# Attention rows normalized after the values product, one VectorE operation per head for mask, scale and maximum, and later waits for the gate rows

## What was changed

- The maximum: for each head one `tensor_tensor_reduce` reads the scores, scales, adds the mask, writes the result and gives the maximum with the sink logit as its starting value. It takes the place of one masking pass and one reduction over four heads and of the maximum with the sink. The context tile reads a zero stretch of the mask.
- The probabilities are transposed without having been divided. The values product has the transposed probabilities as weights and the values as moving data, head by head, so that its result has the queries on the partitions. VectorE multiplies it by the reciprocal sums on its way out (`orow`), TensorE transposes it (two transposes a unit), and ScalarE copies it to where it was before.
- Of the copies of transposed probabilities, ScalarE makes those of blocks 0 and 2 of a unit, VectorE those of blocks 1 and 3, between and around the two halves of a later unit's front.
- The permutation for the queries' rotation comes at the end of a unit on TensorE.
- VectorE's waits for the gate rows and the tokens stand behind the splitting of a column chunk, not ahead of the loop.

```diff
--- before.py
+++ after.py
@@ -271,6 +271,7 @@
         pT = area(22016, 2, 4 * BANK)
+        orow = area(26112, 2, GRP * HD)
         rp = area(27264, 2, BANK)
...
@@ -412,21 +413,15 @@
             lo, hi = max(t - 1, 0), min(t + 1, LAT // P - 1)
             return [(lo * P, (hi - lo + 1) * P), (TOK, P)], [*range(lo, hi + 1), NT]
 
-        def copy_pT(act, u, n):
-
-            for i, _ in enumerate(unit_keys(units[u][0])[1]):
-                act.wait_ge(pt_pe, n + 1)
-                if u >= 2:
-                    act.wait_ge(pv_pe, u - 1)
-                act.activation(pT[:, u % 2, i * BANK:(i + 1) * BANK], ps[:, 4 + n % 2, :], ACT.Copy).then_inc(pt_cp, 1)
-                n += 1
-            return n
-
-        def copy_o(act, u):
-            t, g = units[u]
-            act.wait_ge(pv_pe, u + 1)
-            act.activation(swT[:, 2 * g:2 * g + 2, t * P:(t + 1) * P],
-                           ps[:, 6, 0:2 * P].rearrange("p (c q) -> p c q", c=2), ACT.Copy).then_inc(pv_cp, 1)
+        first_block = [sum(len(unit_keys(units[v][0])[1]) for v in range(u)) for u in range(len(units) + 1)]
+        copied_by = [(pt_cd if i % 2 else pt_cp) for t, _ in units for i, _ in enumerate(unit_keys(t)[1])]
+
+        def pT_copied(pe, n):
+
+            pe.wait_ge(copied_by[n], sum(c is copied_by[n] for c in copied_by[:n + 1]))
+
+        def pT_place(u, i):
+            return pT[:, u % 2, i * BANK:(i + 1) * BANK], ps[:, 4 + (first_block[u] + i) % 2, :]
 
 
         def parts(*places):
@@ -1117,19 +1112,28 @@
                         at += n
                 mm.then_inc(sc_pe, 1)
 
-            n_pt = 0
+            def o_transposes(u):
+
+                pe.wait_ge(pv_cp, u + 1)
+                pe.wait_ge(sq_rp, min(4 + u + 1, 8))
+                if u:
+                    pe.wait_ge(k_cp, 2 * SKV + u)
+                for c in range(2):
+                    mm = pe.transpose(ps[:, 7, c * P:(c + 1) * P], orow[:, u % 2, c * P:(c + 1) * P], ident)
+                mm.then_inc(k_tr, 1)
+
             scores(0)
             scores(1)
             for u, (t, g) in enumerate(units):
                 _, blocks = unit_keys(t)
-                first = n_pt
+                first = first_block[u]
 
                 def p_transposes(i):
 
                     if i == 0:
-                        pe.wait_ge(sc_n, u + 1)
+                        pe.wait_ge(sc_e, u + 1)
                     if first + i >= 2:
-                        pe.wait_ge(pt_cp, first + i - 1)
+                        pT_copied(pe, first + i - 2)
                     for j in range(GRP):
                         mm = pe.transpose(ps[:, 4 + (first + i) % 2, j * P:(j + 1) * P],
                                           Sbuf[u % 3][:, j * BANK + i * P:j * BANK + (i + 1) * P], ident)
@@ -1139,12 +1143,11 @@
 
                     if i == 0 and u:
                         pe.wait_ge(pv_cp, u)
-                    pe.wait_ge(pt_cp, first + i + 1)
-                    for half in range(2):
-                        lo = half * HD
-                        mm = pe.matmul(ps[lo:lo + HD, 6, 0:2 * P], svr[:, blocks[i], g * HD:(g + 1) * HD],
-                                       pT[:, u % 2, i * BANK:(i + 1) * BANK].rearrange(
-                                           "p (c e q) -> p c e q", c=2, e=2)[:, :, half, :],
+                    pT_copied(pe, first + i)
+                    for j in range(GRP):
+                        mm = pe.matmul(ps[:, 6, j * HD:(j + 1) * HD],
+                                       pT[:, u % 2, i * BANK + j * P:i * BANK + (j + 1) * P],
+                                       svr[:, blocks[i], g * HD:(g + 1) * HD],
                                        start=(i == 0), stop=(i == len(blocks) - 1), skip_group_check=True)
                     if i == len(blocks) - 1:
                         mm.then_inc(pv_pe, 1)
@@ -1154,18 +1157,19 @@
                 p_transposes(0)
                 if len(blocks) > 1:
                     p_transposes(1)
-                if u < 4:
-                    q_permuted(4 + u)
-                else:
-                    if u == 4:
-                        pe.wait_ge(sq_rp, 8)
                 for i in range(len(blocks)):
                     if i + 2 < len(blocks):
                         p_transposes(i + 2)
                     values(i)
-                n_pt += len(blocks)
-
-            pe.wait_ge(pv_cp, len(units))
+                    if i == 0 and u:
+                        o_transposes(u - 1)
+                if u < 4:
+                    if u:
+                        pe.wait_ge(k_cp, 2 * SKV + u)
+                    q_permuted(4 + u)
+
+            o_transposes(len(units) - 1)
+            pe.wait_ge(k_cp, 2 * SKV + len(units))
 
             def merged_transpose(n, b):
 
@@ -1543,14 +1547,26 @@
                     a = act.activation(s, s, ACT.Exp, bias=sf[:, 1, j:j + 1], accum_out=sf[:, 2, j:j + 1])
                 a.then_inc(sc_e, 1)
 
-            n_pt = 0
+            def copy_o(u):
+                t, g = units[u]
+                act.wait_ge(k_tr, SKV + u + 1)
+                act.activation(swT[:, 2 * g:2 * g + 2, t * P:(t + 1) * P],
+                               ps[:, 7, 0:2 * P].rearrange("p (c q) -> p c q", c=2), ACT.Copy).then_inc(k_cp, 1)
+
             softmax_exps(0)
             softmax_exps(1)
             for u in range(len(units)):
-                n_pt = copy_pT(act, u, n_pt)
+                for i in range(0, len(unit_keys(units[u][0])[1]), 2):
+                    act.wait_ge(pt_pe, first_block[u] + i + 1)
+                    if u >= 2:
+                        act.wait_ge(pv_pe, u - 1)
+                    to, src = pT_place(u, i)
+                    act.activation(to, src, ACT.Copy).then_inc(pt_cp, 1)
+                if u:
+                    copy_o(u - 1)
                 if u + 2 < len(units):
                     softmax_exps(u + 2)
-                copy_o(act, u)
+            copy_o(len(units) - 1)
 
 
             def merged_copy(n, b):
@@ -1901,7 +1917,7 @@
                 if k in (7, 9, 11, 13):
                     rope_q((k - 7) // 2)
 
-            def softmax_front(u):
+            def softmax_front(u, heads):
 
                 t, g = units[u]
                 _, blocks = unit_keys(t)
@@ -1910,39 +1926,55 @@
                 sf = soft[:, u % 2]
                 dve.wait_ge(sc_pe, u + 1)
                 if u >= 3:
-                    dve.wait_ge(pt_pe, sum(len(unit_keys(units[v][0])[1]) for v in range(u - 2)))
-                src = ps[:, 0:GRP, 0:nk]
-                if t == 4:
-                    dve.tensor_scalar(S, src, HD ** -0.5, None, ALU.mult).then_inc(sc_m, 1)
-                else:
-                    lo = {0: C_SW + P, 3: C_SW3}.get(t, C_SW)
-                    m = cst[:, lo:lo + nk].unsqueeze(1).to_broadcast([P, GRP, nk])
-                    dve.scalar_tensor_tensor(S, src, HD ** -0.5, m, ALU.mult, ALU.add).then_inc(sc_m, 1)
-                dve.wait_ge(sc_m, u + 1)
-                ch.step(dve.tensor_reduce(sf[:, 0, :], S, AX.X, ALU.max))
-                ch.step(dve.tensor_tensor(sf[:, 0, :], sf[:, 0, :], sink[:, GRP * g:GRP * g + GRP], ALU.max))
-                dve.tensor_tensor(sf[:, 3, :], sink[:, GRP * g:GRP * g + GRP], sf[:, 0, :], ALU.subtract)
-                dve.tensor_scalar(sf[:, 1, :], sf[:, 0, :], -1.0, None, ALU.mult).then_inc(sc_mx, 1)
-
-            def softmax_back(u):
-
-                t, g = units[u]
-                nk = len(unit_keys(t)[1]) * P
+                    dve.wait_ge(pt_pe, first_block[u - 2])
+                lo = {0: C_SW + P, 3: C_SW3, 4: C_SW + P}.get(t, C_SW)
+                for j in heads:
+                    a = dve.tensor_tensor_reduce(S[:, j, :], ps[:, j, 0:nk], cst[:, lo:lo + nk], HD ** -0.5,
+                                                 sink[:, GRP * g + j:GRP * g + j + 1], ALU.add, ALU.max,
+                                                 sf[:, 0, j:j + 1])
+                if GRP - 1 in heads:
+                    a.then_inc(sc_m, 1)
+                    dve.wait_ge(sc_m, u + 1)
+                    dve.tensor_tensor(sf[:, 3, :], sink[:, GRP * g:GRP * g + GRP], sf[:, 0, :], ALU.subtract)
+                    dve.tensor_scalar(sf[:, 1, :], sf[:, 0, :], -1.0, None, ALU.mult).then_inc(sc_mx, 1)
+
+            def softmax_sums(u):
+
                 sf = soft[:, u % 2]
                 dve.wait_ge(sc_e, u + 1)
                 ch.step(dve.tensor_tensor(sf[:, 2, :], sf[:, 2, :], sf[:, 3, :], ALU.add))
                 ch.step(dve.reciprocal(sf[:, 4, :], sf[:, 2, :]))
-                for j in range(GRP):
-                    s = Sbuf[u % 3][:, j * BANK:j * BANK + nk]
-                    a = dve.tensor_scalar(s, s, sf[:, 4, j:j + 1], None, ALU.mult)
-                a.then_inc(sc_n, 1)
-
-            softmax_front(0)
-            softmax_front(1)
+
+            def copy_pT(u, i):
+
+                if i >= len(unit_keys(units[u][0])[1]):
+                    return
```

(36 more changed lines are left out.)

## The program it belongs to

```python
def sink_softmax(score_list, sink):
    m = s_sink                                   # a learned logit of each head
    for sc in score_list:
        m = jnp.maximum(m, jnp.max(sc, axis=-1, keepdims=True))
    ps = [jnp.exp(sc - m) for sc in score_list]
    den = jnp.exp(s_sink - m)
    for p in ps:
        den = den + jnp.sum(p, axis=-1, keepdims=True)
    return [p / den for p in ps]
...
    s_ctx = jnp.einsum('bnqhgd,bkhd->bnhgqk', qb, ckf) * scale
    s_band = jnp.einsum('bnqhgd,bnkhd->bnhgqk', qb, kw) * scale
    s_band = jnp.where(mask[None, :, None, None], s_band, -jnp.inf)
    p_ctx, p_band = sink_softmax([s_ctx, s_band], sink)
    o = jnp.einsum('bnhgqk,bkhd->bnqhgd', p_ctx, cvf) + jnp.einsum('bnhgqk,bnkhd->bnqhgd', p_band, vw)
...
    merged = jax.nn.sigmoid(gate_a) * (o_gla @ w_branch_a) + jax.nn.sigmoid(gate_b) * (o_swa @ w_branch_b)
    x = x + gt1 * (merged @ w_out)
```

## The kernel as it stood

| | |
|---|---|
| median of 3 runs | 3026.3 us (3023.89 to 3026.59) |
| profiled execution | 3024.2 us, span 3022.0 us |
| PE busy | 2845.1 us (94% of the span) |
| DVE busy | 2092.7 us (69%) |
| ACT busy | 1608.1 us (53%) |
| DMA, mean | 227 GB/s |
| chain that ended last | PE 89%, DVE 6%, DMA 2%, ACT 2% |

### Its profile

How to read it: one execution, slowest core, us unless ns; L and a number is a source line. 1 busy time by engine, 2 the same in 40 slices (tenths; PEclk the granted TensorE clock), 3 DMA queues, 4 the chain that set the end, 5 groups by cost and what they waited for, 6 DMA issues and landing times.

```text
span 3022.0 us, 38279 instructions
## 1 busy us (share of the span) xinstructions
PE 2845.1 (94%) x13981; PEld 2104.8 (70%) x13981; DVE 2092.7 (69%) x2303; ACT 1608.1 (53%) x1943; POOL 281.0 (9%) x182
## 2 busy tenths in 40 slices
PE   6999899999789999999989987999999999999993
PEld 4788548898568888888868873666666666666662
DVE  2436655445977666777645555888888888888884
ACT  4345334443664444443433343777777777777773
POOL 0000010000000000000020001111112112211111
PEclk9999999999999999999999997999999999999996
DMA  9812442211013334433352269999999999999994
GB/s 376 288 61 74 139 157 70 89 61 55 1 58 126 118 137 140 143 120 131 129 233 84 69 228 362 401 404 394 389 390 377 381 387 389 388 377 391 389 389 169
DMA packets 160788, 684.79 MB, mean 227 GB/s; under 512 B 13940, under 2 KB 14020, under 8 KB 99004
## 3 DMA queue, kind: packets, MB, share of 16 engines
q1 hardware_dynamic: 147216, 613.45, 53.1%
q0 software_dynamic: 11408, 69.78, 7.3%
q10 hardware_dynamic: 2064, 0.26, 0.1%
HBM read 651.91 MB, written 31.60 MB: 226 GB/s over the span
## 4 chain that ended last, share of the span: by engine, by line
PE 89%; DVE 6%; DMA 2%; ACT 2%; issue 1%; POOL 0%; DVEq 0%; POOLq 0%; ACTq 0%; SPq 0%
PE ps L842 37%; PE ps L1308 23%; PE ps L1335 12%; PE ps L861 4%; PE ps L868 3%; PE ps L1281 1%; DVE ar L1920 1%; DVE soft L1922 1%; PE ps L1011 1%; PE ps L806 1%; DMA ring<-w_mod 1%; PE ps L1245 1%; PE ps L976 1%; DMA ar<-mod_rows 1%; PE ps L1115 1%
## 5 line engine op out<-in xcount | busy, mean ns | idle before, releaser
L842 PE MATMUL ps<-split_weights,split_tokens 128*128 128x512 f32 x5040 | 1162.1, 392 | 19.7 <-DVE split_tokens L470 15.8
L842 PEld LDWEIGHTS ps<-split_weights,split_tokens 128*128 128x128 f32 x5040 | 947.6, 189 | 228.7 <-issue 15.1
L1308 PE MATMUL ps<-split_experts,split_xsT 128*80 128x512 f32 x3072 | 709.8, 393 | 4.8 <-DVE split_experts L2065 4.8
L467 DVE TENSOR_TENSOR split_weights<-ring,split_weights 128x512 fp32r<-128x512 f32 x384 | 265.7, 692 | 550.2 <-ACT split_tokens L464 528.3
L463 ACT ACTIVATE split_weights<-ring 128x512 fp32r<-128x512 f32 x384 | 242.8, 632 | 736.9 <-PE ps L842 611.6
L1308 PEld LDWEIGHTS ps<-split_experts,split_xsT 128*80 128x80 f32 x3072 | 455.5, 148 | 257.3 <-DVE split_experts L2065 5.8
L2065 DVE TENSOR_TENSOR split_experts<-hT,split_experts 128x2048 fp32r<-128x2048 f32 x240 | 548.1, 2289 | 76.5 <-ACT split_experts L1643 76.3
L1643 ACT ACTIVATE split_experts<-hT 128x2048 fp32r<-128x2048 f32 x240 | 460.5, 1920 | 153.7 <-PE ps L1308 114.4
L1335 PE MATMUL ps<-split_experts,split_hidT 128*80 128x512 f32 x1536 | 361.0, 394 | 0.0
L1335 PEld LDWEIGHTS ps<-split_experts,split_hidT 128*80 128x80 f32 x1536 | 225.6, 149 | 121.8
L470 DVE TENSOR_TENSOR split_tokens<-hT,split_tokens 128x640 fp32r<-128x640 f32 x304 | 251.5, 827 | 0.0
(11 more groups left out here) (263 smaller groups left out, 1961.9 us busy)
## 6 DMA issues: line engine op xcount, KB each, us to landing
ring<-w_mod SPq DMA_DIRECT2D x96, 1024.0 KB, 5.3
hT<-w_exp_gate SPq DMA_DIRECT2D x80, 1024.0 KB, 7.1
hT<-w_exp_up SPq DMA_DIRECT2D x80, 1024.0 KB, 7.4
hT<-w_exp_down SPq DMA_DIRECT2D x80, 1024.0 KB, 9.2
ring<-w_in SPq DMA_DIRECT2D x64, 1024.0 KB, 5.3
ring<-w_exp_gate SPq DMA_DIRECT2D x32, 1024.0 KB, 8.3
ring<-w_exp_up SPq DMA_DIRECT2D x32, 1024.0 KB, 10.1
ring<-w_exp_down SPq DMA_DIRECT2D x32, 1024.0 KB, 7.5
```

Source lines behind the costliest of these rows:

```text
L467: a = self.eng.tensor_tensor(spW[:, s, 1, :], raw, spW[:, s, 0, :].bitcast(F32), ALU.subtract)
L842: mm = pe.matmul(ps[:, b, :], spX[:, s, x, b * P:(b + 1) * P], spW[:, s, w, :], start=(k == 0 and x == w), stop=(k == n_k - 1 and x == 1))
L1308: mm = pe.matmul(ps[0:CAP, bank + i, :], xsT[:, x, k, :], spE[:, s, w, col:col + BANK], start=(k == 0 and x == w), stop=(k == KT - 1 and x ...
```

## On the chip

Run time stayed within half a per cent, down by 0.21%.

The changed kernel takes 3018.86 us (median of 8 runs, 3014.54 to 3022.55), the kernel before 3026.23 us in runs beside it. The ratio is 0.9979, with a 95% interval of 0.9969 to 0.9989: 7.4 us faster where 13.3 were forecast. The profiled executions have spans of 3022.0 us before and 3017.1 us after.

A forecast was written before the change was run, and what follows sets the result against it. TensorE was taken to set the end, most of the chain of waits being its products. From 3026.3 us, 12.6 for the moved waits and 1 for attention came off: about 3013 us, range 3004 to 3022.

The forecast's parts named there:

- VectorE is the busiest engine of attention and the change relieves it by 25 to 30 us: Attention stage: VectorE, busy 119 of 139 us, was to come down by roughly 25 to 30 us, ScalarE by 14.
- the fused operation was sized low: Attention: the fused operation was to take about as long for four heads as the old masking pass, 2.3 us.
- TensorE gets about 18 us more on the values products and ends near 125 us: Attention: 8 values products a block at 0.1 us, about 18 us more on 60 blocks, plus 40 transposes; TensorE near 125 us.
- Attention changes by -1 us, nearly all of VectorE's saving is given back: Attention stage: VectorE's saving nearly all given back, so the stage changes by -1 us, give or take 7.
- A cycle of waits through three engines: Attention, units with four key blocks: a later front waits for block 3's copy, exponentials, block 0's copy and TensorE; near 8.7 us.
- The moved waits give 12.6 us, and nothing downstream takes it back: Start of output projection: gate rows land before they are asked for, so TensorE's 12.6 us wait goes, with nothing taken back.
- The strongest case named for the other side: Attention: the cycle costs 2 us more in each of 16 large units, with a slow fused operation; 3033 us; slower: 0.06.

## Afterwards

### Why the forecast had the direction right and the size wrong

A large unit is one with 512 keys; eight of the 20 are, four in each half of the stage. The front is VectorE's pass over a unit's scores, in the new kernel one fused operation a head for mask, scale and maximum.

**The main cause.** The change holds two opposite effects. VectorE's waits for the gate rows, moved behind the splitting of weights, give 15.3 us: with them alone the kernel took 3006.3 us against 3025.7 beside it, and the stretch of the gates and the start of the output projection fell from 713.4 to 698.1 us. The rewritten attention costs 9 to 10 us, with a stage of 147.8 us against 138.7 and 137.9 in two traces of the old one (12 us by the medians of the whole kernels). The new form of the values products is what costs it: with the old form put back (values as weights and 256 columns moving, and the division of probabilities with it), fused operation and shared copies kept, the stage takes 128.2 us and the kernel 2998.8 us against 3025.7. Of the kernels that compute the whole result it is the fastest: fused operation and shared copies save 9.7 us of the stage against the kernel with the moved waits alone. A kernel with VectorE's copies in that same order, but the new products, takes 146.9 us for the stage, so 18.7 us belong to the products' form and what comes with it (rows normalized and transposed, no division, the permutation for the queries' rotation at another place). From the exponentials of the fourteenth unit to those of the last, at a granted clock of 1.00 in both, that is 41.8 us against 34.9. How these 18.7 us divide among their parts wasn't measured.

**"VectorE is the busiest engine of attention and the change relieves it by 25 to 30 us": right.** It went from 120.0 to 88.7 us, so 31.3 less, though the fused operation was sized low: four heads of 512 keys were put at 2.3 us, and one head starts each 0.67 us, so 2.7 us. ScalarE fell by 10.5 us, not 14: the group of its copies went from 34.1 to 21.3 us, 12.8 less, and a part of that overlapped with other work.

**"TensorE gets about 18 us more on the values products and ends near 125 us": too low.** The products were put at 0.1 us an instruction. They take 2.79 us for 24 when packed, 0.116 each, and their busy time rose from 32.4 to 57.7 us. The 40 new transposes, left with about 2 us of the forecast's 125 (105 + 18 + 2), are a group of 7.8 us. The stage's TensorE time is 129.2 us. Each product moves only 64 columns, but loads 128 columns of weights of its own. The weight loads of this stage, 72.6 us before, are 113.9 us after. That the loads set the pace is a reading of the rows and no run tests it: the 24 loads behind those products take 2.76 us, and transposes of the same stage, with as many columns of weights and twice as many moving, follow each other as fast, four in 0.43 us. The Trainium skill, TensorE: Matmul & The Clock Gate, section "LDWEIGHTS (loading the stationary operand)", says that a load's time goes with its columns, P of them, and gives it as P/1.2 ns; an estimate from it is 107 ns for 128 columns. The 24 packed loads of this trace, at 115 ns each, are near it.

**"Attention changes by -1 us, nearly all of VectorE's saving is given back": this step failed.** The stage went up by 9.1 us, outside the 7 us allowed either way: more than VectorE's whole saving was given back. A cycle of waits through three engines had been seen and put at 8.7 us for a large unit, "where 7 to 9 us pass now". Its size was close, it takes 8.1. What failed is the comparison with the old pace, which is not the same in the two halves of the stage. The four large units of the first half took 33.5 us together before and 33.5 after. Those of the second took 27.1 before and 31.7 after, with steps of 8.1 us, and lose 4.6 us. With the small units behind them, the time from the exponentials of the fourteenth unit to those of the last is 35.7 us before and 42.5 after, so most of the loss is here. The first half saved nothing: from the first exponentials to those of the eighth unit it is 53.9 us before and 55.5 after. The third unit's exponentials come 9.5 us after the second's where it was 6.7; TensorE's clock has a part in that, as the scores made between them took 3.95 us where they take 2.11 at the full clock. And the way out of the last unit (normalize, transpose, copy, each on another engine) costs 1.9 us more from the last exponentials to the gates' first product, 8.4 us before and 10.3 after, for which the forecast had no term. Nor had it one for TensorE's own work in a large unit, which is just as long as the cycle.

**Why the stage doesn't react to one remedy.** Two limits of 8.1 us a large unit lie over each other. One is TensorE's work, with 0.25 us idle a unit once VectorE's copies are out of the way. The other is a ring of waits: scores wait for the whole front, the next transposes stand behind the scores, VectorE waits 2.6 us for them to copy a block, and the front follows. With all copies given to ScalarE the stage is 146.9 us, with a third of the values products left out (and with them a part of the result) 148.3, with the copies moved within VectorE's order 146.9, and with both the first and the second of these 128.6. The granted clock was not the same in these stages, 0.91 in the one of 148.3 us and 0.94 to 0.96 in the others. From the fourteenth unit to the last, where it was 1.00 in all, the picture is the same: 42.5 us in the changed kernel, 42.3, 41.3 and 41.8 with one edit, 36.1 with both.

**"The moved waits give 12.6 us, and nothing downstream takes it back": right, and sized low.** They give 15.3 us. TensorE stood 12.63 us, and the 15 products behind that took 6.20 us instead of 3.7, at a granted clock of 0.56, near the lower of its two levels (1.2 of 2.4 GHz). The price of an idle gap ended too early in the sum, at the gap's end. The Trainium skill, TensorE: Matmul & The Clock Gate, section "Part 1: The HAM clock gate", tells of a gate with these two states, the lower one after idleness; the trace agrees.

**The sum.** Forecast: 12.6 + 1 = 13.6 us off, to 3013. By the traces: 14.6 less in the gates' stretch, 9.1 more in attention, and +0.6 us in the rest, 4.9 in all; by the medians 7.4. The direction came right because the moved waits gave more than attention lost, and attention's loss had not been foreseen; that part of it is luck. The strongest case named for the other side was a cycle that costs 2 us more in each of 16 large units, for a kernel of 3033 us. Its sum doesn't come out: 16 times 2 us on top of 3013 is 3045, and of units with 512 keys there are eight, which gives 3029. The stage did lose, but the cycle was shorter than thought, and the loss stayed below the gain of the moved waits.

### What to carry to other kernels

When work moves off the busiest engine, add up the engine that receives it in its new shape, and then also the longest ring of waits through the engines' program orders. Compare both with the pace of now in each part of the stage: here large units took 8.4 us on average in its first half and 6.8 in its second, and only the second lost to a limit of 8.1. A product whose roles are swapped, so that the short operand moves and the long one is loaded as weights, should be priced by its weight loads too (here 2.76 us of loads for 24 products that took 2.79). A long idle gap on TensorE costs its length and also the slower products behind it, here 12.6 us and 2.5 more. And where one edit does nothing, try it together with the edit for the second suspect before both are acquitted.

### What the runs showed of the hardware that was not expected

- The fused mask, scale and maximum runs as two instructions: one of 747 ns for 128x512 out of the accumulation banks (615 ns for 384, 348 ns for 128), and a readback of its maximum of 83 ns. With overlap a head of 512 starts each 0.67 us, 2.7 us for four. The masking pass over four such heads took 2.29 us in one instruction, and the maximum as much again, so the fused form saves about 1.9 us for four heads.
- Fifteen products of 512 columns behind a gap of 12.6 us took 6.20 us instead of 3.7 (granted clock 0.56). Gaps of up to 1.49 us in the second half of attention left it at 1.00 (824 to 846 us of the kernel before).
- The start of attention varied by 9 us (735.4 to 744.8 us) among traces of kernels that are the same up to there. The attention stage's length repeated better, 138.7 and 137.9 us in two traces of the same code, and where the granted clock was 1.00 in both, 35.7 and 35.7 us.
